# A two-layer hybrid mixer step: row products streamed by pieces, and the splits of the norm stage moved to VectorE

## The diff under test

The row tiles of chunks 1 and 2 are taken by pieces: for each piece of the width, the products of the three tiles, in three PSUM banks at once, with the transposes of chunk 2 up to three pieces ahead. The latent tiles of chunks 1 and 2 come next, with the transposes of chunk 3 inside latent tiles 2 and 3; then the row tiles and the latent tiles of chunk 3. The first two weight units hold half the depth and all 256 columns, where each held all the depth and 128 columns; in layer 0 the first of them is loaded ahead of the last two modulation units. VectorE makes all low parts of the pieces, and the low parts of the weights of this stage but the first; GpSimd made them. ScalarE's order follows: the squares of chunk 2 stand between the last pieces of chunk 1 in layer 0, the squares of chunk 3 behind the row tiles of chunk 2.

```diff
-NORM_IN_ROWS = {1: 1, 4: 2}
+TOK_ORDER = tuple((p, t) for t0, t1, passes in ((0, 6, (0, 1)), (6, TT, (0, 1))) for p in passes for t in range(t0, t1))
+STREAMED = (0, 1)
+NORM_IN_LATENT = {2: 0, 3: 4}
...
+    def tok_unit(l, u):
+        c0, width = TOK_UNITS[u]
+        if u < 2:
+            src = wcols(w_in, l, COL_AIN, 2 * P)[:, 4 * u:4 * u + 4, :]
+            split_unit(("tok", l, u), [(0, 4, src)], ("half", u), (l, "tok", tok_item(0, TT - 1)))
+        else:
+            split_unit(("tok", l, u), [(0, KF, wcols(w_in, l, c0, width))], 4 + u, (l, "tok", tok_item(1, TT - 1)))
     for m in range(16):
+        if m == 14:
+            tok_unit(0, 0)
         unit(("mod", 0, m), [(0, KF, wcols(w_mod, 0, m * P))], None, (0, "mod", m))
+    tok_unit(0, 1)
...
         load_units(sp, 15, unit_at[("tok", 0, 2)])
+        for t in range(CT, 2 * CT):
+            load_rows(t)
+        load_units(sp, unit_at[("tok", 0, 2)], unit_at[("tok", 0, 5)] + 1)
+        for t in range(2 * CT, TT):
+            load_rows(t)
         for dst, src in ((q_scale, "q_scale"), (edge, "edge"), (pool_mat, "vec_zero")):
             sp.dma_start(dst[:], tab[src]).then_inc(S("const_in"), 16)
-        for t in range(CT, 2 * CT):
-            load_rows(t)
-        load_units(sp, unit_at[("tok", 0, 2)], unit_at[("tok", 0, 4)])
-        for t in range(2 * CT, TT):
-            load_rows(t)
...
(ScalarE)
         split_high(("tok", 0, 0))
-        norm_values(0, 0, 0, 4)
+        scratch = PS[:, 3:5, :].rearrange("p b n -> p (b n)")
+        norm_values(0, 0, 0, 2)
         split_high(("tok", 0, 1))
-        norm_values(0, 0, 4, KF)
+        norm_values(0, 0, 2, 5)
+        for tt in range(CT):
+            squares(0, 1, scratch, (tt,))
+            norm_values(0, 0, 5 + tt, 6 + tt)
...
+            if l:
+                filled(act, l, "norm", KF - 1)
+                squares(l, 1)
             roots(l, 1)
-            squares(l, 2, PS[:, 3:5, :].rearrange("p b n -> p (b n)"))
+            for t in range(CT):
+                row_values(0, t)
+            norm_values(l, 1, 0, 2)
+            split_high(("tok", l, 2))
+            norm_values(l, 1, 2, 5)
+            split_high(("tok", l, 3))
+            norm_values(l, 1, 5, KF)
+            split_high(("tok", l, 4))
+            split_high(("tok", l, 5))
+            for t in range(CT, 2 * CT):
+                row_values(0, t)
+            squares(l, 2, scratch)
             roots(l, 2)
...
(VectorE)
                 v.tensor_copy(XH[:, f, sl], vtmp[:, n % 3, :]).then_inc(S("xn_high"), 1)
-                if f % 2:
-                    dve.wait_ge(S("xn_high"), l * NCH * KF + n + 1)
-                    v.tensor_tensor(XL[:, f, sl], vtmp[:, n % 3, :], XH[:, f, sl].bitcast(F32), ALU.subtract)\
-                        .then_inc(S("xn_low_odd"), 1)
+                dve.wait_ge(S("xn_high"), l * NCH * KF + n + 1)
+                v.tensor_tensor(XL[:, f, sl], vtmp[:, n % 3, :], XH[:, f, sl].bitcast(F32), ALU.subtract)\
+                    .then_inc(S("xn_low"), 1)
...
             norm_factors(l, 1)
             norm_rows(1)
+            norm_dve(l, 1, 0, 3)
+            split_low_beside(("tok", l, 2))
+            norm_dve(l, 1, 3, 6)
+            split_low_beside(("tok", l, 3))
+            norm_dve(l, 1, 6, KF)
+            split_low_beside(("tok", l, 4))
+            split_low_beside(("tok", l, 5))
             norm_factors(l, 2)
-            norm_dve(l, 1)
             norm_rows(2)
             norm_dve(l, 2)
...
(TensorE)
-        norm_turn(0, 0, 0, KF)
...
+            def streamed_rows(ch):
+                turned = 0 if ch or l == 0 else KF
+                banks = [item(l, "tok", tok_item(0, ch * CT + tt))[0] for tt in range(CT)]
+                for k in range(KF):
+                    while turned < min(k + 3, KF):
+                        norm_turn(l, ch, turned, turned + 1)
+                        turned += 1
+                    if ch == 0 and k % 4 == 0:
+                        pe.wait_ge(S("split_low"), split_k[("tok", l, k // 4)] + 1)
+                    low_done(pe, KF * (l * NCH + ch) + k + 1)
+                    for tt in range(CT):
+                        if k == 0:
+                            pe_takes(pe, l, "tok", tok_item(0, ch * CT + tt))
+                        ins = row_products(0, ch * CT + tt, banks[tt], k)
+                        if k == KF - 1:
+                            ins.then_inc(bank_full[banks[tt]], 1)
+
+            for ch in STREAMED:
+                streamed_rows(ch)
+            pe.wait_ge(S("split_low"), split_k[("tok", l, 5)] + 1)
+            for p, t in TOK_ORDER[2 * CT:]:
...
+                for k in range(KF):
+                    if p and t in NORM_IN_LATENT and k % 2 == 0:
+                        f = NORM_IN_LATENT[t] + k // 2
+                        norm_turn(l, 2, f, f + 1)
+                    ins = row_products(p, t, b, k)
+                ins.then_inc(bank_full[b], 1)
```

More of the change, by code:

```diff
@@ L160, with tok_item @@
 NORM_IN_OUT = {5: (0, 0, 3), 6: (0, 3, 6), 7: (0, 6, 8)}
-NORM_IN_ROWS = {1: 1, 4: 2}
+TOK_ORDER = tuple((p, t) for t0, t1, passes in ((0, 6, (0, 1)), (6, TT, (0, 1))) for p in passes for t in range(t0, t1))
+STREAMED = (0, 1)
+NORM_IN_LATENT = {2: 0, 3: 4}
+def tok_item(p, t):
+    return TOK_ORDER.index((p, t))
 def later(u):
@@ L496, in wcols @@
         return w[l].rearrange("(k p) n -> p k n", p=P)[:, :, c0:c0 + width]
+    def tok_unit(l, u):
[5 more added lines that the diff above has]
+            split_unit(("tok", l, u), [(0, KF, wcols(w_in, l, c0, width))], 4 + u, (l, "tok", tok_item(1, TT - 1)))
     for m in range(16):
+        if m == 14:
+            tok_unit(0, 0)
         unit(("mod", 0, m), [(0, KF, wcols(w_mod, 0, m * P))], None, (0, "mod", m))
+    tok_unit(0, 1)
     for l in range(DEPTH):
-        for u, (c0, width) in enumerate(TOK_UNITS):
-            split_unit(("tok", l, u), [(0, KF, wcols(w_in, l, c0, width))], 2 + u if u < 2 else 4 + u,
-                       (l, "tok", (TT if u < 2 else 2 * TT) - 1))
+        for u in range(0 if l else 2, len(TOK_UNITS)):
+            tok_unit(l, u)
         last_in[0] = last_in[1] = (l, "tok", 2 * TT - 1)
+        last_in[2] = last_in[3] = (l, "tok", tok_item(0, TT - 1))
         for u, c0 in enumerate(FEAT_COLS):
@@ L519, in hybrid_step @@
             last_in[d] = (l, "out", 3 * TT - 1)
+        for u in range(2):
+            last_in[("half", u)] = max(last_in[2], last_in[3])
     arrivals = [0] * 4
@@ L525, in split_dest @@
     def split_dest(d):
+        if d in (("half", 0), ("half", 1)):
+            return bs[:, 0:2, :, 4 * d[1]:4 * d[1] + 4, :].rearrange("p u a k c -> p a k u c")
         if d >= 6:
@@ L544, in raw_unit, with raw_values @@
             return ws_raw[:, in_place[n], 1]
-        return raw[:, n % 4, :, 0:units[n][0][0][2].shape[-1]]
+        width = units[n][0][0][2].shape[-1]
+        if width == 2 * P:
+            return raw[:, n % 4].rearrange("p (k u) c -> p k (u c)", u=2)
+        return raw[:, n % 4, :, 0:width]
+    def raw_values(n):
+        x = raw_unit(n)
+        return x.rearrange("p k (u c) -> p k u c", u=2) if x.shape[-1] == 2 * P else x
     split_no = {u: k for k, (u, _, _) in enumerate(split_plan)}
@@ L605, in low_done @@
     def low_done(eng, n):
-        eng.wait_ge(S("xn_low_even"), (n + 1) // 2)
-        if n // 2:
-            eng.wait_ge(S("xn_low_odd"), n // 2)
+        eng.wait_ge(S("xn_low"), n)
     Y_PIECES = [(ch, j) for ch in range(NCH) for j in range(KF - 1)] + [(ch, KF - 1) for ch in range(NCH)]
@@ L660, in _ @@
                 sp.dma_start(park_lo[:, :, sl], XL[:, :, sl].bitcast(F32)).then_inc(S("parked"), 16)
-                if ch == 0:
+                if l and ch == 0:
                     load_units(sp, unit_at[("tok", l, 4)], unit_at[("tok", l, 5)] + 1)
@@ L757, in split_high, with squares @@
                 filled(act, *free_after)
-            a.activation(split_dest(dest)[:, 0], raw_unit(n), ACT.Copy).then_inc(S("split_high"), 1)
-        def squares(l, ch, out=xhat):
+            a.activation(split_dest(dest)[:, 0], raw_values(n), ACT.Copy).then_inc(S("split_high"), 1)
+        def squares(l, ch, out=xhat, tts=range(CT)):
             if l and out is not xhat:
@@ L764, in squares @@
                 act.wait_ge(S("roots"), l * NCH + ch)
-            for tt in range(CT):
+            for tt in tts:
                 t = ch * CT + tt
@@ L802, in _ @@
         split_high(("tok", 0, 0))
-        norm_values(0, 0, 0, 4)
+        scratch = PS[:, 3:5, :].rearrange("p b n -> p (b n)")
+        norm_values(0, 0, 0, 2)
         split_high(("tok", 0, 1))
-        norm_values(0, 0, 4, KF)
+        norm_values(0, 0, 2, 5)
+        for tt in range(CT):
+            squares(0, 1, scratch, (tt,))
+            norm_values(0, 0, 5 + tt, 6 + tt)
         for l in range(DEPTH):
-            filled(act, l, "norm", KF - 1)
-            squares(l, 1)
-            roots(l, 1)
```

(78 more changed lines are left out.)

## The program it belongs to

```python
for l in range(DEPTH):                       # 2 layers
    xn = _rmsnorm(h, norm_g) * (1 + scale) + shift      # scale, shift: silu(c) @ w_mod + b_mod
    a_in, a_z, b_in, b_z, q_lat, kv_lat, k_rope, c_z, g_all = _split_cols(xn @ w_in)
    ya = (fourier_mix(a_in) * silu(a_z)) @ w_br_a
    yb = (pool_mix(b_in) * silu(b_z)) @ w_br_b
    yc = (latent_attention(q_lat, kv_lat, k_rope, cache) * silu(c_z)) @ w_br_c
    y  = sigmoid(g0) * ya + sigmoid(g1) * yb + sigmoid(g2) * yc
    h  = h + gate * (y @ w_out)
y = _rmsnorm(h, final_norm_g)
```

## Baseline

| what | us |
|---|---|
| time, median of 3 (lowest, highest) | 2187.26 (2186.45, 2188.17) |
| the profiled execution: time, span | 2187.37, 2185.4 |
| PE busy | 2111.0 (97%) |
| DVE, ACT, POOL busy | 1045.1 (48%), 880.8 (40%), 761.3 (35%) |
| PE's share of the chain that ended last | 86% |

### One profiled run, no edit

How to read it: one execution, slowest core, us unless ns; L and a number is a source line. 1 busy time by engine, 2 the same in 40 slices (tenths; PEclk the granted TensorE clock), 3 DMA queues, 4 the chain that set the end, 5 groups by cost and what they waited for, 6 DMA issues and landing times.

```text
span 2185.4 us, 36221 instructions
## 1 busy us (share of the span) xinstructions
PE 2111.0 (97%) x13131; PEld 2029.3 (93%) x13131; DVE 1045.1 (48%) x2639; ACT 880.8 (40%) x2211; POOL 761.3 (35%) x740
## 2 busy tenths in 40 slices
PE   6999999999999999999999999999999999999997
PEld 4899978898899999999989998898898999999997
DVE  2441167788855677663162313787885011120313
ACT  2421268888821212113152214888876122121312
POOL 1323134554421243333441322444543123443252
PEclk9999999999999999999999999999999999999999
DMA  9811000000343333224255100000023111111132
GB/s 278 257 49 31 26 1 1 2 1 2 138 143 98 93 87 94 78 74 142 70 195 165 31 11 26 1 2 1 2 79 142 37 49 37 51 44 44 54 126 87
DMA packets 198496, 155.69 MB, mean 71 GB/s; under 512 B 12764, under 2 KB 190128, under 8 KB 197296
## 3 DMA queue, kind: packets, MB, share of 16 engines
q1 hardware_dynamic: 198320, 153.38, 23.0%
HBM read 124.89 MB, written 28.48 MB: 70 GB/s over the span
## 4 chain that ended last, share of the span: by engine, by line
PE 86%; DVE 5%; issue 3%; ACT 3%; DMA 1%; SPq 1%; POOL 0%; DVEq 0%; ACTq 0%; POOLq 0%
PE ps L1695 23%; PE ps L1697 23%; PE ps L1696 23%; PE ps L1888 6%; PE ps L1913 3%; PE ps L1914 3%; DVE probsT L1553 1%; DVE partmax L1540 1%; DMA raw<-in_w_mod 1%; PE ps L1931 1%; PE ps L1892 1%; PE ps L1705 1%; ACT sum_inv_rows L920 1%; DVE mod_sums L1352 1%; ACT mixed_out L932 0%
## 5 line engine op out<-in xcount | busy, mean ns | idle before, releaser
L1695 PE MATMUL ps<-xn_high,split_br 128*128 128x384 f32 x1584 | 531.7, 336 | 0.0
L1697 PE MATMUL ps<-xn_high,split_br 128*128 128x384 f32 x1584 | 529.3, 334 | 0.0
L1696 PE MATMUL ps<-xn_low,split_br 128*128 128x384 f32 x1584 | 529.2, 334 | 0.0
L1030 ACT ACTIVATE sigmoids<-ps 128x384 f32<-128x384 f32 x144 | 70.4, 492 | 613.8 <-PE ps L1697 613.8
L1072 POOL TENSOR_TENSOR split_br<-raw,split_br 128x1024 fp32r<-128x1024 f32 x82 | 198.1, 2417 | 318.7 <-ACT split_br L758 318.7
L1696 PEld LDWEIGHTS ps<-xn_low,split_br 128*128 128x128 f32 x1584 | 297.4, 188 | 0.0
L1695 PEld LDWEIGHTS ps<-xn_high,split_br 128*128 128x128 f32 x1584 | 297.4, 188 | 0.0
L1697 PEld LDWEIGHTS ps<-xn_high,split_br 128*128 128x128 f32 x1584 | 297.3, 188 | 0.0
L1553 DVE TENSOR_TENSOR probsT<-ps,probsT 128x384 fp32r<-128x384 f32 x384 | 213.4, 556 | 85.1 <-ACT probsT L913 49.2
L897 ACT ACTIVATE probs<-ps,negmax 128x384 f32<-128x384 f32 (+1 forms) x400 | 229.3, 574 | 5.4 <-DVE negmax L1546 5.4
L913 ACT ACTIVATE probsT<-ps 128x384 fp32r<-128x384 f32 x384 | 188.6, 491 | 86.4 <-PE ps L1888 55.4
(11 more groups left out here) (232 smaller groups left out, 4123.9 us busy)
## 6 DMA issues: line engine op xcount, KB each, us to landing
raw<-in_w_in SPq DMA_DIRECT2D x74, 512.0 KB, 4.0
raw<-in_w_mod SPq DMA_DIRECT2D x48, 512.0 KB, 5.3
park_high<-xn_high SPq DMA_DIRECT2D x6, 1536.0 KB, 6.2
park_low<-xn_low SPq DMA_DIRECT2D x6, 1536.0 KB, 10.8
xn_high<-park_high SPq DMA_DIRECT2D x2, 4608.0 KB, 16.2
rows<-in_x_sample SPq DMA_DIRECT2D x16, 512.0 KB, 6.6
raw<-in_w_out SPq DMA_DIRECT2D x16, 512.0 KB, 6.6
rows_mid<-rows SPq DMA_DIRECT2D x9, 512.0 KB, 2.6
```

What stands on the lines that cost most here:

```text
L1695: mm(out, wh, xh, start=first, stop=False)
L1696: mm(out, wh, xl, start=False, stop=False)
L1697: return mm(out, wl, xh, start=False, stop=last)
```

## A guess before measuring

TensorE was taken as the bound except for short holes in each layer's norm stage. Layer 0 (7 us ahead, about 4 back, most of 2 to 3 of waits gone) gains near 5, layer 1 gains 2: together 7, so 2180 us, range 2176 to 2185.

## Timing with the edit

New time over old: 0.9934, so faster.

The changed kernel takes 2173.13 us, median of 4 runs (2172.89 to 2173.6), against 2186.86 us for the kernel before on the same chip (4 runs, 2186.19 to 2188.17). The ratio is 0.9934 with a 95% interval of 0.9922 to 0.9946: 13.7 us faster, where 7 were forecast. The profiled execution took 2173.16 us, with a span of 2171.3 us.

A forecast was written before the change was run, and what follows sets the result against it.

The forecast's parts named there:

- the side: Whole kernel: the sign of the change, faster by over 0.2% at chance 0.75, within 0.2% 0.19, slower 0.06.
- its 7 us: Norm stages of both layers: total gain forecast, near 5 us in layer 0 and 2 in layer 1.
- a piece costs VectorE about 1 us: Chunk 1, layer 0: cast 0.36 plus low part 0.56 per piece; eight pieces take some 10 us with other work.
- when GpSimd is still: Norm-stage pieces: the condition under which VectorE's cast takes 0.36 and its low part 0.56 us.
- Chunk 1 is 7 us ahead.: Layer 0: chunk 1's last product comes near 60 us, where three tiles before would have ended near 67.2.
- forecast 60: Layer 0: time in us near which the last product of chunk 1 was expected.
- the 1.5 us forecast for one more weight unit ahead: Layer 0: loading 512 KB ahead of the last modulation units, at 345 GB/s, moves the start by about 1.5 us.
- About 4 us go back: Layer 0, behind chunk 1: chunk 2's root, row scaling, transpose and first piece lie bare, costing about 4 us.
- 2 to 3 us of waits in chunks 2 and 3 vanish.: Layer 0: most of the remaining 2 to 3 us of waits vanish, chunk 3's pieces lying under latent products.
- Layer 1 gains 2.: Layer 1, chunk 1 ready beforehand: about 4.5 us of idle time go and 2.5 come back, a gain of 2.
- VectorE starves both streamed chunks: Slower case, chance 0.06: VectorE alone makes every piece and weight split; half clock for a tile per layer; about 2191 us.
- the 2191 that was named: Whole kernel: time in us of the slower case, with starved streamed chunks and half clock after the bare gap.

## Looking back

### Why the prediction was wrong: the side was right, the size was half

**The main cause.** The kernel became 13.7 us faster (2186.86 to 2173.13) for two reasons. The larger, by the medians, is the move of the low parts from GpSimd to VectorE: with the order of work left as it was, it gave 8.3 us (2179.41 against 2187.74; 5.0 to 10.3 by the interval of the ratio). The new order, with the low parts left on GpSimd, gave 5.5 us (2182.2 against 2187.74; 3.1 to 7.0). Their sum is 13.8; the intervals leave room for an overlap of a few us. The prediction priced the order, and took the move to VectorE for a load alone; that its 7 us lie near what the order gave by itself is in part chance, since its terms were worked out at VectorE's undisturbed pace.

**The step that failed: what the move to VectorE is worth.** The prediction counted it as a load, "a piece costs VectorE about 1 us", and put at nothing the relief, that is, what VectorE's operations had paid beside GpSimd. The number for VectorE alone, a cast of 0.36 and a low part of 0.56, was right; all 48 low parts now take 0.56. Before, VectorE's low parts had a median of 1.23 us and casts went up to 2.5, because GpSimd was at work beside them. The prediction said "when GpSimd is still" and then did not ask what the old kernel paid while it was not. With the move alone, layer 0's last latent tile was read 4.33 us sooner (131.97 instead of 136.30 us), and layer 1's norm stage took 3.62 us less (74.72 instead of 78.34). In the kernel before, GpSimd (first fence) split two weights in 73.54 to 78.50 us, and VectorE (second fence) came to the end of its first two casts of chunk 3 only at 78.99:

```profile
73.54 4.96 POOL L1072 TENSOR_TENSOR split_latent<-raw,split_latent 128x1024 fp32r<-128x1024 f32 x2 [2.03 <-ACT split_latent L758]
78.80 1.04 POOL L1079 TENSOR_TENSOR xn_low<-xn_value,xn_high 128x384 fp32r<-128x384 f32 x1 [0.30 <-DVE xn_high L1322]
```

```profile
76.45 2.54 DVE L1322 CAST xn_high<-xn_value 128x384 fp32r<-128x384 f32 x2 [2.53 <-ACT xn_value L791]
79.03 1.23 DVE L1325 TENSOR_TENSOR xn_low<-xn_value,xn_high 128x384 fp32r<-128x384 f32 x1
```

Two casts that take 0.7 us alone took 2.54. GpSimd could make the first piece's low part only behind them, from 78.80 to 79.84 us, and ScalarE's next values and TensorE's next transpose followed it:

```profile
79.92 3.53 ACT L791 ACTIVATE xn_value<-ps,modT,scaleT 128x256 f32<-128x256 f32 x8 [1.90 <-issue]
80.89 0.55 PE L1722 MATMUL ps<-ident,xhat 128*128 128x128 f32 x3 [1.92 <-ACT xn_value L791]
```

The trace puts TensorE's wait of 1.92 us down to ScalarE; the cause lies behind it, with GpSimd and VectorE. That VectorE's operations are stretched by contention, and not by a hand-over or by GpSimd's own pace, was shown by spare subtractions on GpSimd beside the changed kernel, for which nothing waited: the time rose to 2189.66 us, above the 2188.42 of the kernel before. How much of the 8.3 us is contention, and how much GpSimd's own 1.04 us per low part, no run separates.

The Trainium skill, "SBUF — State Buffer", section "Who interferes with whom", says that a VectorE instruction with two SBUF inputs contends with a GpSimd instruction that reads SBUF, as casts and copies in the two-port modes can, and that the one which comes second "fully blocks" instead of sharing. The trace agrees: a cast beside a GpSimd operation of 1.14 us took 0.98 us, ending 0.21 us after it, and 0.35 us alone.

**"Chunk 1 is 7 us ahead."** It was about 9, 67.9 - 59.1 = 8.8: the last product came at 59.1 us (forecast 60), and before, three tiles would have ended at 57.0 + 5.1 + 2 x 2.88 = 67.9, not 67.2; ScalarE read row tiles 6 to 8 at 2.88 us from each other (89.72, 92.60 and 95.48 us). One reason is that the start moved less than the 1.5 us forecast for one more weight unit ahead: the modulation's result came 1.41 us later (44.08 and 45.49 us), but the first cast only 0.55 (46.54 and 47.09). In the kernel before, two small VectorE operations on the scale stood beside GpSimd's first weight split (43.29 to 45.64 us); in the changed kernel that split ends at 42.05, and they are short:

```profile
44.31 1.43 DVE L1358 SCALAR_TENSOR_TENSOR scaleT<-modT,vecT 128x8 f32<-128x8 f32 x2
```

```profile
45.71 0.25 DVE L1398 SCALAR_TENSOR_TENSOR scaleT<-modT,vecT 128x8 f32<-128x8 f32 x2
```

With chunk 1's products held back until all eight pieces were ready, and everything else as in the changed kernel, the time was 2179.28 us (8.5 us faster than before instead of 13.7), and layer 0's last latent tile was read 4.96 us later. So the mechanism stood.

**"About 4 us go back" in the bare gap behind it.** Right: 3.6 us with 1.45 us busy lost 2.15, and the stretch of 11.5 us behind it had a granted clock of 0.85, which is 30% of it at 1.2 instead of 2.4 GHz; by an estimate from that share it cost half of 3.45 us, 1.7 us. Together 3.9.

**"2 to 3 us of waits in chunks 2 and 3 vanish."** Row tiles 1 to 8 of layer 0 took 33.2 us before (62.1 to 95.3). Eight tiles of 2.88 and 16 transposed pieces that add 0.33 each (0.69 us for a transpose with three products, 0.36 for the products alone) come to 28.3: 4.9 us were lost, not 2 to 3. The busy column of the kernel before shows 2.6 us of idle time there, in line with the forecast's 2 to 3. It is short because a product's end is modelled: where the rows of the kernel before show no idle time at all, a transposed piece can still come late, as the third of these does, 0.81 us behind the second instead of 0.69:

```profile
74.97 0.49 PE L1722 MATMUL ps<-ident,xhat 128*128 128x128 f32 x3
75.66 0.49 PE L1722 MATMUL ps<-ident,xhat 128*128 128x128 f32 x3
76.47 0.55 PE L1722 MATMUL ps<-ident,xhat 128*128 128x128 f32 x3
```

So layer 0 gains 8.8 - 3.9 + 4.9 = 9.8 us by these terms, less 1.1 us of small losses in the changed kernel behind 74.2 us: from there to 127.4 are 53.2 us, for 52.1 of work (nine latent tiles of 4.53, three row tiles, eight transposed pieces). That gives 8.7; measured were 8.83, by ScalarE's read of layer 0's last latent tile (136.30 and 127.47 us).

**"Layer 1 gains 2."** It gained 4.86 (from chunk 2's root to the read of the last latent tile, 78.34 and 73.48 us). Of 4.5 us of idle time, 2.5 were to come back as a gap behind chunk 1; that gap was 1.7 us long and 1.40 busy, since chunk 2's root and row scaling were ready under chunk 1's products. Idle time of the stage in layer 1 fell from 4.7 to 1.0 us (the columns of the stretches from 1121.7 to 1200.9 before, 1113.0 to 1187.3 after), a gain of 3.7; the other 1.2 us lay in what the columns count as busy.

**The slower side: "VectorE starves both streamed chunks".** It did not: TensorE waited 0.6 us for VectorE's low parts in layer 0 and 0.4 in layer 1. The half clock came in layer 0 only. With spare work on GpSimd something like it did come (3.6 us of such waits in layer 0, 2189.66 us, near the 2191 that was named), but with GpSimd as its cause and not VectorE's own load. Chunk 3 needs its cover: with its rows, and two weight splits among its pieces, ahead of all latent products, the kernel took 2184.65 us, 3.1 us faster than the kernel before instead of 13.7.

### What to carry to other kernels

Before pricing work that changes engines, compare an operation's shortest, median and longest duration over the whole run. A factor of two or more on the engine that stays (here 0.56, 1.23 and, for casts, 2.5 us) is a reason to look whether the long ones end just behind an operation of a neighbour; where they do, as here, taking work off the neighbour can pay even if the first engine then does more. Measure lost time of a stage as its length less the work in it at full speed, since the busy column came out 2.3 and 1.2 us short in the two layers here. When products are streamed under their inputs, look for what those products had covered, and put other work (here the latent products) into that place.

### What the runs showed of the hardware that was not expected

VectorE's cast and subtraction on SBUF tiles did not slow down in proportion beside a GpSimd subtraction that had started first; they ended only after it: 2.72 us for a low part of 0.56 that started 0.07 us behind a GpSimd weight split of 2.37 us. GpSimd was held up less: in the kernel before, its weight split took 2.35 us where it came first (at 43.29 us, with VectorE's two scale operations stretched beside it), and 2.67 us where it started 0.46 us before the end of a VectorE low part (at 50.14 us; the low part ran from 49.36 to 50.60).
